# Even mixer of a two-layer decoder step: attention in eight units of half a block's heads, five of them inside the input panels, three among the gate's matmuls

**Profiler page.** How to read it: one execution, slowest core, us unless ns; L and a number is a source line. 1 busy time by engine, 2 the same in 40 slices (tenths; PEclk the granted TensorE clock), 3 DMA queues, 4 the chain that set the end, 5 groups by cost and what they waited for, 6 DMA issues and landing times.

```text
span 2225.0 us, 41360 instructions
## 1 busy us (share of the span) xinstructions
PE 2150.4 (97%) x16632; PEld 2058.0 (92%) x16632; DVE 1033.4 (46%) x1301; ACT 707.4 (32%) x910; POOL 275.2 (12%) x285
## 2 busy tenths in 40 slices
PE   7999999999899999999999999999888899999997
PEld 7999999997799999999999999999834599999997
DVE  5442444555564423445443344566735364423444
ACT  5431222323435412223441222222225244412221
POOL 1001001300140000013000000403035330000003
PEclk9999999996899999999999999999989899999998
DMA  3235223220032222222222222232379522222221
GB/s 129 85 101 132 84 86 101 89 104 33 20 107 85 97 83 85 85 97 82 86 92 88 81 89 94 90 111 84 114 207 270 156 77 94 95 84 81 89 97 66
DMA packets 68853, 218.62 MB, mean 98 GB/s; under 512 B 10669, under 2 KB 23021, under 8 KB 68688
## 3 DMA queue, kind: packets, MB, share of 16 engines
q1 hardware_dynamic: 59440, 192.70, 26.3%
q0 software_dynamic: 9328, 24.75, 4.2%
HBM read 212.65 MB, written 5.78 MB: 98 GB/s over the span
## 4 chain that ended last, share of the span: by engine, by line
PE 89%; DVE 4%; DMA 2%; ACT 2%; SPq 2%; issue 1%; DVEq 0%; ACTq 0%
PE ps L592 83%; DMA raw<-down 1%; PE ps L917 1%; DVE rinv L1326 1%; SPq L483 1%; DVE w_lo L1316 1%; DMA keys<-pool_kt 1%; SPq L466 1%; ACT prob L1126 1%; PE ps L944 1%; PE ps L849 0%; PE ps L681 0%; PE ps L680 0%; PE ps L707 0%; ACT w_hi L1059 0%
## 5 line engine op out<-in xcount | busy, mean ns | idle before, releaser
L592 PE MATMUL ps<-hx_hi,w_hi 128*128 128x272 f32 x3376 | 703.1, 290 | 17.0 <-DVE hx_lo L1337 13.8
L1059 ACT ACTIVATE w_hi<-raw 128x1024 fp32r<-128x1024 f32 (+2 forms) x299 | 335.9, 1124 | 1188.1 <-PE ps L592 1155.7
L592 PE MATMUL ps<-hx_hi,w_lo 128*128 128x272 f32 x3376 | 700.2, 289 | 0.0
L592 PE MATMUL ps<-hx_lo,w_hi 128*128 128x272 f32 x3376 | 697.5, 288 | 0.0
L592 PEld LDWEIGHTS ps<-hx_hi,w_hi 128*128 128x128 f32 x3376 | 532.1, 189 | 20.8 <-issue 14.3
L592 PEld LDWEIGHTS ps<-hx_lo,w_hi 128*128 128x128 f32 x3376 | 532.0, 189 | 0.0
L592 PEld LDWEIGHTS ps<-hx_hi,w_lo 128*128 128x128 f32 x3376 | 528.2, 189 | 0.0
L1316 DVE TENSOR_TENSOR w_lo<-raw,w_hi 128x1024 fp32r<-128x1024 f32 (+2 forms) x299 | 423.2, 1415 | 125.1 <-ACT w_hi L1059 124.8
L592 PE MATMUL ps<-hid_hi,w_hi 128*128 128x272 f32 x1408 | 291.8, 288 | 4.2 <-DVE w_lo L1316 4.2
L592 PE MATMUL ps<-hid_lo,w_hi 128*128 128x272 f32 x1408 | 291.5, 288 | 0.0
L592 PE MATMUL ps<-hid_hi,w_lo 128*128 128x272 f32 x1408 | 291.4, 288 | 0.0
(11 more groups left out here) (282 smaller groups left out, 1566.0 us busy)
## 6 DMA issues: line engine op xcount, KB each, us to landing
raw<-gu SPq DMA_DIRECT2D x176, 512.0 KB, 3.2
raw<-down SPq DMA_DIRECT2D x64, 704.0 KB, 4.1
keys<-pool_kt SPq DMA_DIRECT2D x128, 144.0 KB, 3.9
vals<-pool_v POOLq DMA_DIRECT2D x128, 128.0 KB, 3.9
raw<-odd_in SPq DMA_DIRECT2D x21, 512.0 KB, 3.2
raw<-even_in SPq DMA_DIRECT2D x14, 512.0 KB, 3.2
raw<-even_out SPq DMA_DIRECT2D x8, 512.0 KB, 3.2
raw<-odd_out SPq DMA_DIRECT2D x8, 512.0 KB, 4.2
```

What stands on the lines that cost most here:

```text
L592: last = pe.matmul(acc[slot][0:m, a, 0:TH], w, r[:, t, a * TH:(a + 1) * TH], start=(begin and t == tiles[0] and one == 0), stop=((end if s ...
L1059: act.activation(w_hi[slot][:, 0:cols], raw[slot][:, 0:cols], ACT.Copy).then_inc(w_hi_done, 1)
```

**Starting point.**

| what | value |
|---|---|
| time, median of 3 runs | 2225.06 us (2223.39 to 2225.11) |
| span of the profiled execution | 2225.0 us |
| TensorE (PE) busy | 2150.4 us, 97% of the span |
| TensorE weight loads (PEld) busy | 2058.0 us, 92% |
| VectorE (DVE) busy | 1033.4 us, 46% |
| ScalarE (ACT) busy | 707.4 us, 32% |
| the chain that ended last | TensorE 89%, VectorE 4%, DMA 2%, ScalarE 2% |
| mean granted TensorE clock | 0.978 |

**Reference program.**

```python
def even_mixer(h, buf_k, buf_v, w_in, w_out, sinks, rel_bias, ln_g, ln_b, w_s, b_s):
    p = h @ w_in
    q, k, v, u, g = jnp.split(p, ...)
    ...
        a, nk, nv = swa_prompt(q, k, v, sinks, rel_bias)
    ...
    sg, v_rows = spatial_gate(u, g, ln_g, ln_b, w_s, b_s)
    return jnp.concatenate([a, sg], axis=-1) @ w_out, nk, nv, v_rows

def swa_prompt(q, k, v, sinks, rel_bias):        # blocks of 128 queries, keys of the block and of the one before
    ...
    sc = jnp.einsum('bnqhgd,bnjhd->bnhgqj', qb, kk) * (HEAD_DIM ** -0.5)
    sc = sc + t5_bias(dist, rel_bias)
    sc = jnp.where(mask[None, :, None, None], sc, NEG)
    p = sink_softmax(sc, sinks)
    o = jnp.einsum('bnhgqj,bnjhd->bnqhgd', p.astype(v.dtype), vv)

def spatial_gate(u, v, ln_g, ln_b, w_s, b_s):
    u = gelu(u); v = layer_norm(gelu(v), ln_g, ln_b)
    y = jnp.einsum('gij,bcjgd->bcigd', tril(w_s), vc) + b_s...
    return u * y, v
```

**Patch.** A unit of attention is now half the heads of one block (two heads of each key head), eight units for four blocks. A unit's scores take banks 4 and 5, its turned probabilities banks 5 and 6, the values bank 7, and the gate's sums banks 0 to 3. From input panel 9 on each panel is cut in two: after the first half of its matmuls TensorE makes the values of unit t-11 and the scores of unit t-9, and after the second half it turns unit t-10. So units 0 to 4 have their scores inside panels 9 to 13; units 5 to 7 come between the four gate groups. The layer norm of the gate's v comes earlier, and the order of VectorE and ScalarE follows. The first part of output panels 0 and 1 is set among the end of the attention. Bias and sinks are loaded in the new order of heads.

```diff
--- before.py
+++ after.py
@@ -187,15 +187,19 @@
...
         put = region(region_h, end_h)
-        prob = [put(f"prob{s}", [P, HEADS, 2 * WIN]) for s in range(2)]
-        prob_t = put("prob_t", [P, 2, HEADS, WIN])
-        v_tok = put("v_tok", [P, BLOCKS, P])
+        PROB = [P, GROUP, 2 * WIN]
+        prob = [at(f"prob{s}", PROB, F32, t.manual_sbuf_range[0]) for s, t in enumerate((gate, rms))]
+        PROB_T = [P, 2, GROUP, WIN]
+        prob_t = [at(f"prob_t{s}", PROB_T, F32, mix_lo.manual_sbuf_range[0] + GROUP * size([P, T]) + s * size(PROB_T))
+                  for s in range(2)] + [put(f"prob_t{s}", PROB_T) for s in (2, 3)]
         v_new = put("v_new", [DS, DB, P])
...
@@ -418,7 +425,13 @@
...
-        SGU_PIECE, SWA_PIECE, SWA_S_PIECE = 0, SGT, SGT + BLOCKS
+        EVEN_ORDER = ("block0", "block1", "gate0", "gate1", "block2", "gate2", "gate3", "block3", "sample")
+
+        def even_piece(kind, i=""):
+            return EVEN_ORDER.index(f"{kind}{i}")
+
+        UNITS = 2 * BLOCKS
+        FIRST_SWA = K_TILE + 1
...
@@ -669,12 +682,15 @@
...
             def gate_matmul(g):
 
-                b0 = 4 + 2 * (g % 2)
+                b0 = 2 * (g % 2)
                 if g == 0:
+                    pe.wait_ge(acc_read, EVEN_OUT - 1)
                     pe.wait_ge(v_ln_done, 5)
                     pe.wait_ge(sgu_masked, 2)
+                if g == 1:
+                    pe.wait_ge(v_tok_done, 2)
                 if g >= 2:
-                    pe.wait_ge(mix_ready, SGU_PIECE + g - 1)
+                    pe.wait_ge(mix_ready, g - 1)
...
@@ -686,83 +702,93 @@
 
             def turn_v():
 
+                pe.wait_ge(acc_read, S_EVEN + V_TILE + 1)
+                for n in range(BLOCKS):
+                    last = pe.transpose(ps[:, 6, n * P:(n + 1) * P], pre[:, V_TILE, n * P:(n + 1) * P], ident[:])
+                last.then_inc(v_turned, 1)
+
+            def turn_v_new():
+
...
-                    last = pe.transpose(ps[0:DS, 5 + b // 4, (b % 4) * P:(b % 4 + 1) * P],
+                    last = pe.transpose(ps[0:DS, 2 + b // 4, (b % 4) * P:(b % 4 + 1) * P],
...
-            def swa_score(n):
-
-                if n == 0:
-                    pe.wait_ge(acc_read, EVEN_OUT)
+            def swa_score(u):
+
+                n, pair = u // 2, u % 2
+                if u == 0:
+                    pe.wait_ge(acc_read, S_EVEN + K_TILE + 1)
+                    pe.wait_ge(v_ln_read, 5)
+                else:
+                    pe.wait_ge(swa_biased, u)
+                if u >= 2:
+                    pe.wait_ge(swa_copied, halves_before(u - 1))
                 k0 = swa_halves(n)[0]
-                for h in range(HEADS):
-                    if n and h % GROUP == 0:
-                        pe.wait_ge(swa_biased, 2 * (n - 1) + h // GROUP + 1)
-                    r = HD * (h // GROUP)
-                    last = pe.matmul(ps_flat[:, h * 2 * WIN + k0 * WIN:(h + 1) * 2 * WIN],
-                                     pre[r:r + HD, Q_TILE + h % GROUP, n * WIN:(n + 1) * WIN],
+                for i in (0, 2, 1, 3):
+                    r = HD * (i // 2)
+                    at0 = 4 * 512 + i * 2 * WIN
+                    last = pe.matmul(ps_flat[:, at0 + k0 * WIN:at0 + 2 * WIN],
+                                     pre[r:r + HD, Q_TILE + 2 * pair + i % 2, n * WIN:(n + 1) * WIN],
                                      pre[r:r + HD, K_TILE, (n - 1 + k0) * WIN:(n + 1) * WIN], start=True, stop=True)
-                    if h % GROUP == GROUP - 1:
-                        last.then_inc(swa_scored, 1)
-
-            def swa_values(n):
-
...
+            def swa_turn(u):
+
+                pe.wait_ge(swa_prob, u + 1)
+                pe.wait_ge(swa_biased, u + 2)
+                pe.wait_ge(swa_copied, halves_before(u))
+                for j in swa_halves(u // 2):
+                    if u < 2:
+                        pe.wait_ge(v_tok_done, 1)
+                    for i in range(GROUP):
+                        last = pe.transpose(ps[:, 6 - j, i * WIN:(i + 1) * WIN], prob[u % 2][:, i, j * WIN:(j + 1) * WIN], ident[:])
+                    last.then_inc(swa_turned, 1)
+
+            def swa_values(u):
+
+                n, pair = u // 2, u % 2
+                pe.wait_ge(swa_copied, halves_before(u + 1))
+                if n and pair == 0:
+                    pe.wait_ge(mix_done, even_piece("block", n - 1) + 1)
+                cols = slice(pair * 2 * WIN, (pair + 1) * 2 * WIN)
+                for j in swa_halves(n):
+                    for kv in range(2):
+                        last = pe.matmul(ps[kv * HD:(kv + 1) * HD, 7, cols], v_tok[:, n - 1 + j, kv * HD:(kv + 1) * HD],
+                                         prob_t_of(u)[:, j, 2 * kv:2 * kv + 2, :], start=(j == swa_halves(n)[0]), stop=(j == 1))
                 last.then_inc(swa_out, 1)
...
+            def swa_sample_turn():
+
+                pe.wait_ge(swa_prob, UNITS + 1)
+                pe.wait_ge(swa_copied, halves_before(UNITS))
+                for g in range(2):
+                    pe.transpose(ps[:, 6, g * P:(g + 1) * P], prob_s[:, g, 0:WIN], ident[:])
+                    last = pe.transpose(ps[0:DS, 6, (2 + g) * P:(3 + g) * P], prob_s[:, g, WIN:WIN + DS], ident[:])
+                last.then_inc(swa_turned, 1)
...
@@ -771,23 +797,50 @@
                     pe.wait_ge(hx_done, DT + t + 1)
                 for t in range(EVEN_IN):
                     n = S_EVEN + t
-                    panel(n, n % 2, hx_hi, hx_lo, range(DT), split_input if t == 0 else None)
+                    if t < FIRST_SWA:
+                        panel(n, n % 2, hx_hi, hx_lo, range(DT), split_input if t == 0 else None)
+                    else:
+                        panel(n, n % 2, hx_hi, hx_lo, range(DT // 2), end=False)
+                        if t == FIRST_SWA + 1:
+                            turn_v()
+                        if t >= FIRST_SWA + 2:
+                            swa_values(t - FIRST_SWA - 2)
+                        swa_score(t - FIRST_SWA)
+                        panel(n, n % 2, hx_hi, hx_lo, range(DT // 2, DT), begin=False)
+                        if t >= FIRST_SWA + 1:
+                            swa_turn(t - FIRST_SWA - 1)
                     if t == 0:
                         stats(sumsq_steps(1))
                         pe.wait_ge(even_landed, EVEN_LOADS)
-                    if SGT <= t <= SGT + 4:
-                        turn_g(t - SGT)
-                for g in range(SGT):
-                    gate_matmul(g)
-                    if g == 0:
-                        swa_score(0)
-                turn_v()
-                for n in range(BLOCKS):
-                    if n + 1 < BLOCKS:
-                        swa_score(n + 1)
-                    else:
-                        swa_sample_score()
-                    swa_values(n)
+                    if t == SGT:
+                        turn_g(0)
+                        turn_g(1)
+                    if t == SGT + 1:
+                        turn_g(2)
+                        turn_g(3)
+                    if t == SGT + 2:
+                        turn_g(4)
+                gate_matmul(0)
+                turn_v_new()
+                swa_values(3)
+                swa_score(5)
+                gate_matmul(1)
+                swa_turn(4)
+                swa_values(4)
+                swa_score(6)
+                gate_matmul(2)
+                swa_turn(5)
+                swa_values(5)
+                swa_score(7)
+                gate_matmul(3)
+                swa_turn(6)
+                swa_values(6)
+                swa_sample_score()
+                swa_turn(7)
+                mixer_out_begin(EVEN_OUT, SGU_TILES, even_piece("gate", 3) + 1, (0,))
+                swa_values(7)
+                swa_sample_turn()
+                mixer_out_begin(EVEN_OUT, SGU_TILES, even_piece("gate", 3) + 1, (1,))
                 swa_sample_values()
                 mixer_out(EVEN_OUT, SGU_TILES, SWA_TILES, EVEN_PIECES)
 
@@ -1149,38 +1206,53 @@
...
+                    if t == FIRST_SWA:
+                        act.wait_ge(v_turned, 1)
+                        act.activation(v_tok[:].rearrange("p n c -> p (n c)"), ps[:, 6, :], ACT.Copy).then_inc(v_tok_done, 1)
+                    if t >= FIRST_SWA + 1:
+                        swa_copies(t - FIRST_SWA - 1)
+                    if t == U_TILE + 1:
+                        gelu(U_TILE)
+                        gelu(U_TILE + 1)
+                        swa_upper(0)
+                    if t > U_TILE + 1:
+                        gelu(t)
+                    if K_TILE <= t < EVEN_IN - 1:
+                        swa_exps(t - K_TILE)
+                act.wait_ge(v_turned, 2)
+                act.activation(v_new[:].rearrange("p (a b) c -> p a (b c)", a=2), ps[0:DS, 2:4, :], ACT.Copy).then_inc(v_tok_done, 1)
+                swa_upper(1)
+                gate_upper(0)
+                swa_copies(4)
+                swa_exps(5)
```

(193 more changed lines are left out.)

74 lines of the change are left out of this document (24 added, 50 removed).

**Predicted.** TensorE was taken to set the end: 50.5 us work, 2.5 us smaller matmuls, 10 us clock excess and 3 us waits make 66 us for 77.5 us, 11 us less, so 2214 us, range 2204 to 2223 us.

**After the run.** New time over old: 0.9921, so faster.

The changed kernel took 2208.88 us (median of 4 runs, 2201.08 to 2213.13) where the kernel before, beside it, took 2225.09 us (2223.39 to 2230.10): the ratio is 0.9921, with a 95% interval of 0.9894 to 0.9947. That is 16.2 us less. The profiled execution of the changed kernel is the shortest of the four, with a span of 2199.5 us.

A forecast was written before the change was run, and what follows sets the result against it.

The forecast's parts named there:

- Five units inside the panels run at full clock and hide their softmax: Input panels: five units between dense matmuls at full clock without waits; about 9 us per panel holds about 7 us of VectorE.
- The feared outcome: Mixed panels lower the clock, 6 us towards 10 us each; about 20 us more, near 2233 us; slower by over 0.2%: 0.07.
- The clock falls again with the first gate group behind the panels: Rest behind the panels, about 40 us: same gate matmuls lower the clock again, for less work; 10 us of excess.
- The excess before the change: Gate and attention before the change: some 37 us at half clock, of which an estimated 17 us is excess.
- No work taken away, and 2.5 us more for smaller value matmuls: Gate and attention: work near 50.5 us at full clock stays; cutting values into smaller matmuls adds 2.5 us.
- Waits shrink from 10 to 3 us: TensorE in gate and attention: waits, mostly for the softmax, shrink from 10 us to about 3 us, at the sample's attention end.

**Why the prediction was right, and which of its terms were off.**

**The outcome.** The forecast was 2214 us, 11 us less than before, with a range of 2204 to 2223 us. The kernel took 2208.9 us (ratio 0.9921, 0.9894 to 0.9947). It was faster as forecast, by 16 us instead of 11. The main cause is TensorE's clock: from the first input panel of the even mixer to its late output panels the time at half clock fell from 47 to 18 us. A pair of gate instructions (the two of one matmul) takes 0.72 us at half and 0.41 us at full, so I estimate that a microsecond at half gives back about 0.42 us: 12 us of the 18.9 us by which the even mixer became shorter in the traces (216.7 to 197.8 us). Shorter waits gave 4.2 us (10.2 to 6.0 us idle) and cheaper scores about 3 us.

**Five units inside the panels run at full clock and hide their softmax: right.** In the changed kernel every 4 us window of the mixed panels has a granted clock of 1.00, and the panels grew by 12.0 us with hardly any idle time (0.8 us in 98 us). With the same five units run behind the panels the kernel took 2242.2 us, with 18 us more idle time and most of the gate at half clock. The feared outcome, mixed panels that pull the clock down, did not come.

**The clock falls again with the first gate group behind the panels: wrong.** I argued that the rest begins with the same gate matmuls, and set 10 us of excess (time lost to half clock) for it. The trace shows 1.00 through the first three gate groups, up to about 541.5 us, 18.5 us after the first gate matmul, and again in the fourth. The 18 us that are left at half lie in the attention behind the third and fourth group and at the end of the sample's attention. They make an excess near 8 us; that this is close to the 10 us is luck, as they stand elsewhere. What I missed is that before the change four groups stood almost in a row, and now one group of 3.9 us at a time lies between values, scores and turns. With three of the groups put in a row, and nothing else ahead of them altered, the clock fell in the second of the three and the kernel took 2214.3 us. With all four in a row behind a short wait it ran them at half throughout and took 2222.4 us, about the time before the change. The row is not the whole account, though: before the change the clock fell already 3 us into the first group, with dense panel matmuls ahead of it, and the same group holds it now. Why it does is open.

**What the gate does to the clock.** Half of its matmuls use one row of the array. With these made as matmuls of 128 rows (so without the bias), the kernel before kept its clock through the gate and took 2204.4 us, about the gain of the whole change; part of that, some 6 us, is that a pair of gate instructions then takes 0.22 us instead of 0.41 us. Whether the rows themselves or the shorter gate held the clock is not shown. The Trainium skill, page "TensorEngine Tiling (Array Packing)", Key Properties, says that changing the tiling mode drains the engine. The 0.41 us of a pair in the mixed sequence and 0.22 us in the uniform one would agree with that if the one-row matmuls run in another mode; no run here shows their mode, or parts a drain from other costs.

**The excess before the change: under-sized.** I counted 37 us at half clock before, worth 17 us, from the first fall to the return at 551 us. The windows behind that have more of it (0.56 to 0.93 in several up to 595 us), so the stage had 47 us at half, worth about 20 us. The saved excess is 12 us, where the prediction had 7 us (17 less 10).

**No work taken away, and 2.5 us more for smaller value matmuls: wrong in sign.** The values cost the same: 1.08 us for a unit, 2.16 us for a block, where a block took 2.18 to 2.25 us at full clock with the larger matmuls. The scores became cheaper: the four of a unit now alternate between rows 0-63 and rows 64-127 of the array, and two units take 2.12 us where a block took 2.96 us. With only that order changed in the kernel before, its block took 2.00 us; the total of 2222.7 us (one run) does not show a gain, and the wait for VectorE grew by 3.3 us. The Trainium skill, page "TensorE: Matmul & The Clock Gate", Part 3, says that a weight load overlaps with matmuls in flight only when its row group differs from theirs. The 2.00 us with the row halves in turn, beside 2.96 us with equal halves in a row, agree with that.

**Waits shrink from 10 to 3 us: over-sized.** They shrank from 10.2 to 6.0 us. The copies of turned probabilities still end some waits (2.6 us for the values), the turns have 1.8 us, and the end of the sample's attention 1.3 us. Against the forecast the trace so has 5 us more from the clock, 5 us more from the work and 3 us less from the waits. The measured time lies 5 us below the forecast.

**What to carry to other kernels.**

Try whether a run of small matmuls can be spread one group at a time among other work of the same engine: here the gate's groups ran at full clock when mixed with attention (2208.9 us), and the clock fell to half in the second of three when they stood in a row (2214.3 us). Give a chain that crosses engines banks of its own, so that it can run inside a dense stretch of the bounding engine: here the same units took 2242.2 us behind the panels, more than the 2225.1 us before the change. Look for the granted clock beside the busy share before pricing any stretch, and compare the time of a single matmul at full clock before putting a gain down to the clock: of what the 128-row matmuls gained in the kernel before, some 6 us were their own shorter time.

**What was not expected of the hardware.**

- TensorE's clock fell to half 3 us into the gate with the engine busy without a gap (0.97 from 513 to 514 us before the change, 0.50 behind).
- When matmuls of one row and of 128 rows take turns, each one's two instructions take 0.41 us at full clock; when all have 128 rows they take 0.22 us, with the same columns and count.
- Alternating the two row halves from one 64-row matmul to the next takes a block's scores from 2.96 to 2.00 us at full clock.
- One binary varies with its clock: the four executions of the changed kernel had mean clocks of 0.987, 0.983, 0.983 and 0.981 and took 2201.1, 2208.8, 2209.0 and 2213.1 us. Between the traces before and after, the odd mixer, which the change leaves alone, took 204.2 and 196.0 us.
